# The decay rows of the attention scores, laid over 48 and 36 partitions, with the window row no longer stored twice

### What is the reference?

```python
def shared_kv(h, g_kv, w_kv, b_f):
    ...
    log_f = jax.nn.log_sigmoid(f_logit.astype(F32) + b_f.astype(F32))
    cum = jnp.cumsum(log_f, axis=1).transpose(0, 2, 1)      # 16 heads x 256 positions
    return k, v, cum

def fox_attention(q, k, v, cum):                            # 16 heads, 128-query blocks
    ...
        s = jnp.einsum('bhqd,bhkd->bhqk', q_i, k) * scale
        s = s + c_i[..., :, None] - cum[:, :, None, :]
        s = jnp.where(kpos[None, :] <= qpos[:, None], s, NEG_INF)
        p = jax.nn.softmax(s, axis=-1)
    ...

def mlstm_chunkwise(q, k, v, i_pre, f_pre):                 # 4 heads, layers 1 and 2
    ...
    Dlog = b[:, :, :, None, :] - b[:, :, None, :, :] + ig[:, :, None, :, :]
    ...
```

### What does the change do?

CNR becomes a tile of 256 columns in the place of CG (VectorE has read CG for the last time when it clears CNR), where before it was 384 columns over the constants that only the first two layers need. Its memset covers 48 partitions instead of 128, and one copy and one subtraction fill it instead of two each. In f_scores the row product comes behind the query-key product of its part of the bank, over 48 partitions; the one product of 384 columns becomes one of 256 and one of 128, which reads the first 128 columns again. In m_scores the row product goes over 36 partitions instead of 128, and the memset of GRR covers those 36.

```diff
--- before.py
+++ after.py
@@ -184,7 +184,6 @@
         RAW = [at(f"raw{i}", (KT, 128), o + 8 * kb * i) for i in range(RING)]; o += 8 * kb * RING
         WH = [at(f"wh{i}", (KT, 128), o + 8 * kb * i, F32R) for i in range(2)]; o += 16 * kb
         WL = [at(f"wl{i}", (KT, 128), o + 8 * kb * i, F32R) for i in range(2)]; o += 16 * kb
-        CST_AT = o
         CST = at("cst", (N_CST,), o); o += 4 * N_CST
         PRM = at("prm", (N_PRM,), o); o += (4 * N_PRM + 63) // 64 * 64
         MOD = at("mod", (12, 16), o); o += 768
@@ -301,7 +300,7 @@
         FE = [m(f"fe{i}", (T,), 82 + i) for i in range(2)]
         CG = m("cg", (T,), 84)
         CN = m("cn", (T,), 85)
-        CNR = at("cnr", (384,), CST_AT + 4 * NDIST, F32R)
+        CNR = m("cnr", (T,), 84, F32R)
         TF = [m(f"tf{i}", (384,), 86 + 1.5 * i) for i in range(2)]
         PF = [m(f"pf{i}", (384,), off) for i, off in enumerate((89, 90.5, 80))]
         c_keep = nc.dram_tensor("c_keep", (8, P, 2, 4, 256), F32, kind="Internal").ap()
@@ -572,8 +571,8 @@
                 e.wait_ge(s_grl, l + 1)
                 bank = claim(6)
                 e.wait_ge(s_pk, 1)
-                mm(bank[:, :], PK[:, h:h + 1].to_broadcast([P, 128]),
-                   GRR[:, :, :].rearrange("p a t -> p (a t)"), True, True).then_inc(s_rb, 1)
+                mm(bank[:, :], PK[0:36, h:h + 1].to_broadcast([36, 128]),
+                   GRR[0:36, :, :].rearrange("p a t -> p (a t)"), True, True).then_inc(s_rb, 1)
                 release[6] = (s_ee, c + 1)
                 bank = claim(7)
                 e.wait_ge(s_qk, 8 * l + 2 * h + 2)
@@ -806,9 +805,11 @@
                 bank = claim(b)
                 e.wait_ge(s_ev, J_FOX + h + 1)
                 e.wait_ge(s_fd, 2)
-                mm(bank[:, 0:384], PK[:, h:h + 1].to_broadcast([P, 128]), CNR[:, :], True, False)
-                mm(bank[:, 0:256], QF[:, h, 128:256], KF[:, h, :], False, False)
-                mm(bank[:, 256:384], QF[:, h, 0:128], KF[:, h, 0:128], False, True).then_inc(s_fs, 1)
+                row = PK[0:48, h:h + 1].to_broadcast([48, 128])
+                mm(bank[:, 0:256], QF[:, h, 128:256], KF[:, h, :], True, False)
+                mm(bank[:, 0:256], row, CNR[0:48, :], False, True)
+                mm(bank[:, 256:384], QF[:, h, 0:128], KF[:, h, 0:128], True, False)
+                mm(bank[:, 256:384], row, CNR[0:48, 0:128], False, True).then_inc(s_fs, 1)
                 release[b] = (s_fm, h + 1)
 
             def f_turned(h):
@@ -2206,11 +2207,9 @@
                 settled(stt(cg, cg, 0.0, cn, ALU.min, ALU.subtract))
                 settled(e.tensor_tensor_scan(cn, ONES[0:16, :], cg, 0.0, ALU.mult, ALU.add))
                 settled(ts(cn, cn, -(128.0 ** 0.5), None, ALU.mult))
-                settled(e.memset(CNR[:, :].bitcast(F32), 0.0))
-                e.tensor_copy(CNR[0:16, 0:256], cn)
-                settled(e.tensor_copy(CNR[0:16, 256:384], cn[:, 0:128]))
-                tt(CNR[32:48, 0:256], cn, CNR[0:16, 0:256].bitcast(F32), ALU.subtract)
-                tt(CNR[32:48, 256:384], cn[:, 0:128], CNR[0:16, 256:384].bitcast(F32), ALU.subtract).then_inc(s_fd, 1)
+                settled(e.memset(CNR[0:48, :].bitcast(F32), 0.0))
+                settled(e.tensor_copy(CNR[0:16, :], cn))
+                tt(CNR[32:48, :], cn, CNR[0:16, :].bitcast(F32), ALU.subtract).then_inc(s_fd, 1)
 
             def v_turned(v):
                 e.wait_ge(s_kt, v + 1)
@@ -2307,7 +2306,7 @@
             e.memset(ONES[:, :], 1.0).then_inc(s_one, 1)
             e.memset(TINY, 1e-30).then_inc(s_one, 1)
             e.memset(EPSC, EPS).then_inc(s_one, 1)
-            e.memset(GRR[:, :, :].bitcast(F32), 0.0).then_inc(s_one, 1)
+            e.memset(GRR[0:36, :, :].bitcast(F32), 0.0).then_inc(s_one, 1)
             for b in range(4):
                 e.wait_ge(s_ct0, b + 1)
                 q = slice(512 * b, 512 * b + 512)
```

### Where does the old version spend its time?

How to read it: one execution, slowest core, us unless ns; L and a number is a source line. 1 busy time by engine, 2 the same in 40 slices (tenths; PEclk the granted TensorE clock), 3 DMA queues, 4 the chain that set the end, 5 groups by cost and what they waited for, 6 DMA issues and landing times. The chain is left out here.

```text
span 3251.5 us, 49384 instructions
## 1 busy us (share of the span) xinstructions
PE 3097.4 (95%) x20306; PEld 2691.7 (83%) x20306; DVE 2512.2 (77%) x3122; ACT 1568.5 (48%) x2327; POOL 0.2 (0%) x4
## 2 busy tenths in 40 slices
PE   4899999999999999999999999999998899999998
PEld 3788778888888878888888888888887788888887
DVE  7998999798988788777887666778659677656765
ACT  2455654444444556765544444345443455434454
POOL 0000000000000000000000000000000000000000
PEclk7999999999999999999999999999999999999999
DMA  9777869898988645553687666776554553654453
GB/s 409 302 307 303 315 229 357 334 336 331 339 335 327 237 176 207 205 217 141 251 325 266 239 222 206 272 246 226 208 179 162 189 183 128 220 184 166 143 187 111
DMA packets 136976, 790.24 MB, mean 243 GB/s; under 512 B 20081, under 2 KB 38897, under 8 KB 46001
## 3 DMA queue, kind: packets, MB, share of 16 engines
q1 hardware_dynamic: 108002, 754.65, 62.6%
q10 hardware_dynamic: 28752, 32.45, 3.1%
HBM read 769.28 MB, written 17.76 MB: 242 GB/s over the span
## 5 line engine op out<-in xcount | busy, mean ns | idle before, releaser
L1517 DVE TENSOR_TENSOR wl<-raw,wh 128x2048 fp32r<-128x2048 f32 x479 | 1096.6, 2290 | 243.3 <-ACT wh L873 243.1
L395 PE MATMUL bk<-HX,wh 128*128 128x512 f32 x4592 | 1112.8, 395 | 1.9 <-issue 1.2
L395 PEld LDWEIGHTS bk<-HX,wh 128*128 128x128 f32 x4592 | 842.8, 188 | 174.1 <-issue 1.9
L873 ACT ACTIVATE wh<-raw 128x2048 fp32r<-128x2048 f32 x479 | 913.8, 1908 | 48.4 <-DMA raw<-in_w_in 26.9
L395 PEld LDWEIGHTS bk<-HX,wl 128*128 128x128 f32 x4592 | 571.4, 188 | 29.7 <-DVE wl L1517 6.8
L395 PE MATMUL bk<-HX,wl 128*128 128x256 f32 x4592 | 578.8, 278 | 2.9 <-DVE wl L1517 2.9
L395 PE MATMUL bk<-hb,wh 128*128 128x512 f32 x2048 | 492.7, 393 | 6.9 <-ACT hb L873 5.9
L1525 DVE SCALAR_TENSOR_TENSOR raw<-raw,cb 128x2048 f32<-128x2048 f32 x192 | 437.2, 2284 | 13.8 <-DMA raw<-in_w_ada 13.8
L395 PEld LDWEIGHTS bk<-hb,wh 128*128 128x128 f32 x2048 | 375.5, 188 | 83.3 <-ACT hb L873 6.7
L395 PEld LDWEIGHTS bk<-hb,wl 128*128 128x128 f32 x2048 | 256.3, 188 | 13.1 <-DVE wl L1517 2.7
L395 PE MATMUL bk<-hb,wl 128*128 128x256 f32 x2048 | 259.1, 279 | 1.4 <-DVE wl L1517 1.4
(11 more groups left out here) (277 smaller groups left out, 2680.0 us busy)
## 6 DMA issues: line engine op xcount, KB each, us to landing
raw<-in_w_ada SPq DMA_DIRECT2D x192, 1024.0 KB, 6.6
raw<-in_w_up SPq DMA_DIRECT2D x128, 1024.0 KB, 5.5
raw<-in_w_down SPq DMA_DIRECT2D x128, 1024.0 KB, 5.3
raw<-in_w_in SPq DMA_DIRECT2D x68, 1024.0 KB, 5.4
raw<-in_kv_w SPq DMA_DIRECT2D x33, 1024.0 KB, 4.8
raw<-in_w_out SPq DMA_DIRECT2D x32, 1024.0 KB, 5.0
raw<-in_s_w_in SPq DMA_DIRECT2D x32, 1024.0 KB, 4.8
raw<-in_fox_w_in SPq DMA_DIRECT2D x32, 1024.0 KB, 4.8
```

Source lines behind the costliest of these rows:

```text
L395: return e.matmul(o_, l_, r_, start=start, stop=stop, skip_group_check=True)
L873: return e.activation(o_, i_, f, **kw)
L1517: return e.tensor_tensor(o_, a_, b_, op)
```

### What were the times without the change?

| | before |
|---|---|
| median of 3 runs | 3246.94 us (3245.94 to 3253.25) |
| the profiled execution's own time | 3253.25 us |
| span of the profile | 3251.5 us |
| TensorE busy | 3097.4 us (95%) |
| VectorE busy | 2512.2 us (77%) |
| ScalarE busy | 1568.5 us (48%) |

### What was predicted before the run?

TensorE was taken to bound the kernel where the change acts. 3246.9 us plus 1.5 us for half-exposed added weight loads, with 0 for all else, gave 3248.4 us, range 3243 to 3255 us.

### Did it help?

The edit cost 0.63% of the run time.

The changed kernel took 3266.35 us (median of 4 runs, 3263.66 to 3271.54), the kernel before 3247.36 us beside it (4 runs, 3245.94 to 3253.25): 19 us between the medians. The ratio is 1.0063, with a 95% interval of 1.0048 to 1.0078: slower by 20 us (16 to 25 us). Five more executions of the changed kernel are on record, 3268.23 to 3276.19 us; the median of all nine is 3268.43 us. The span of the profiled execution went from 3251.5 to 3265.3 us, by 13.8 us; the profiled execution of before was the slowest of its four.

What follows compares the result with a forecast made beforehand.

Steps and rivals of the forecast that it cites:

- What bounds the stretch: Where the sixteen heads are scored, TensorE is busy 116.00 of 116.00 us, so only what it gains or loses counts.
- The split into two row products: In f_scores, one more product and one more 0.190 us weight load per head, half of the load exposed: +1.5 us.
- Fewer rows cost nothing: In scoring a head, the row product's columns stay 384, so its 0.17 us stays; fewer rows add nothing.
- The row products of m_scores: First two layers: eight products (median 475 ns) keep 512 columns and one load each; 36 rows instead of 128 change nothing.
- The shorter work on VectorE is worth nothing: Gate rows: a memset (0.38 us), a copy (0.21 us) and a subtraction shrink or go; beside a full TensorE worth 0.
- The other side: Slower: alternating products over 128 and 48 rows exposes four loads a head, 12.2 us, giving 3259 us; chance of slower 0.12.

### Why was the prediction wrong?

The measured time, 3266.35 us, lies 18 us above the 3248.4 us predicted, and above the range.

**What bounds the stretch: right.** The prediction said that only what TensorE gains or loses counts where the heads are scored, since it is busy there without a break. After the change TensorE was still busy 116.00 of 116.00 us from 2944 to 3060 us, with fewer products done, and the stretch from the layer ahead to the product behind the scores grew by as much (12.4 us) as the sixteen heads did (12.3 us).

**The split into two row products: right in size, by a guess.** It was to add one product and one load a head, half of the load exposed, +1.5 us in all. With the split and the new order kept but the rows put back to 128, the sixteen heads took 109.47 us where the kernel before took 107.98 us, 1.5 us more; with 96 rows 108.76 us, 0.8 us more. The half was a guess between 0 and 3.0 us, and what of this is the load no run here shows. The 0.74 us that the prediction read for a head holds for the second and third heads alone; from the fourth on the kernel before takes 0.83 or 0.84 us.

**Fewer rows cost nothing: this is the step that failed.** The prediction priced a row product by its columns and let the count of rows fall from 128 to 48 and 36 for free. The main cause of the measured loss is that in each head's scores TensorE now goes from 128 rows to 48 and back twice, between products that before followed each other without a stop. The sixteen heads, with the slabs between, took 120.31 us instead of 107.98 us, and 10.8 us of these 12.3 us went away when the rows alone were put back to 128. With 96 rows instead of 48 and 36, all else as in the change, the scores of a head took 0.83 us where the change took 1.50 us; with the two 48-row products put next to each other, so that two changes of the row count were left instead of four, 1.12 us, and the sixteen heads 114.91 us. That makes about 0.17 us for each change, and shows that neither idle rows as such nor the short products are the main cost. Of the mechanism, the trace shows that the load for a product behind such a change starts no earlier than the product itself (2959.85 and 2959.85 us), where loads before ran ahead under the running product. The Trainium skill, TensorEngine Tiling (Array Packing), Key Properties, states that changing the tiling mode drains TensorE. The 0.17 us a change, and its absence with 96 rows, agree, if the products over 48 rows run in another mode than those over 128, which is inferred. How the 0.17 us divides between the tail of the product ahead and the load behind, no run here shows.

**The row products of m_scores: the same step, smaller.** The prediction expected nothing of the 36 rows. Around the first of the eight, the stretch from the transposes ahead of it to the next slab went from 1.02 to 1.41 us; 8 x 0.4 = 3.2 us is the estimate for all. In the traces the last of the eight came on average 2.4 us later after the first than with 128 or 96 rows. In the time it can't be told from nothing: with 36 rows in m_scores as the only edit the kernel took 1.0001 times as long as before, with an interval of 0.9992 to 1.0011.

**The shorter work on VectorE is worth nothing: not contradicted.** Clearing and filling the gate rows got shorter while TensorE was busy 20.00 of 20.00 us. With the rows of the products put back to 128 the kernel took 1.0013 times as long as before (1.0003 to 1.0022), so the dropped copy and subtraction and the shorter tile bought nothing that shows.

**The other side was named, and priced near what the scores of the heads lost, in part by luck.** As the strongest way to a slower kernel the prediction had that alternating products over 128 and 48 rows could expose four loads a head, 4 x 0.19 x 16 = 12.2 us, and so 3259 us. In the traces the sixteen heads lost 12.3 us, but about 11 us of it with the changes of rows and the rest with the split; that the sums meet so closely is luck. The same price was not put on the row products of m_scores, and the measured time is 7 us above 3259 us. What was wrong was to leave this way outside the range, which ended at 3255 us. That such a change has a price could have been seen beforehand: the kernel before already goes from products of other shapes to the 64-row products of the windowed attention's scores, and its trace shows the loads standing still there. TensorE's weight loads of the kernel before around one of them, the idle time before the load in brackets:

```profile
1354.69 0.63 PEld L395 LDWEIGHTS bk<-ta,va 128*64 128x64 f32 x8
1355.49 0.73 PEld L395 LDWEIGHTS bk<-ka,qa 64*128 64x128 f32 x8 [0.17 <-issue]
1356.34 3.51 PEld L395 LDWEIGHTS bk<-HX,wh 128*128 128x128 f32 x16
```

**What stays open.** The scores of the heads (12.4 us from the layer ahead to the product behind) and the mLSTM row products (2.4 us) make 15 us, and the measured ratio stands for 20 us, 16 to 25 by its interval. The two profiles differ by 13.8 us alone, and the profiled execution of before was 6 us above its median. The kernel before had medians of 3247.4, 3251.0 and 3251.9 us in the three comparisons; against the 34 executions of the later two (median 3251.2 us) the nine of the changed kernel (median 3268.4 us) are 17 us longer. The parts do not add up to the whole either: the change without the 36 rows in m_scores gave a ratio of 1.0041 and those 36 rows alone 1.0001, the whole change 1.0063, with intervals wide enough to hide the difference. And with half of the changes in the heads' scores the kernel still took 1.0047 times as long as before, where its trace says that some 6 us came back. So the few us that are left are within what moves the same kernel: in the four traces with 128 or 96 rows in m_scores, the product ahead of the FoX layer from which its stretch is counted starts anywhere from 2643.4 to 2646.4 us. Nothing in the traces places them.

### What carries over to other kernels?

Narrowing a product to the partitions that hold data saved nothing here (the scores of a head took 0.83 us over 96 rows and over 128), and over 48 rows it cost about 0.17 us at each border to a full product; where between 96 and 48 rows the cost sets in, no run here shows. Where narrow products are wanted, put them next to each other, so that they share two borders, or leave the zero rows in. And before a changed shape is called free, look in the trace for a place where the kernel already alternates such shapes: an idle time put down to "issue" in front of a weight load, on an engine that is otherwise full, is a sign of the price, though not its size (6.3 us in the changed kernel, where the changes of rows cost some 13 us).

### What did the runs show of the hardware that had not been expected?

- A change between products of 128 rows and of 48 rows cost TensorE about 0.17 us on average over both directions (5.5 us for 32, 10.9 us for 64), at a granted clock of 1.00 (2.4 GHz) in that stretch; between 128 and 96 rows it cost nothing that shows (0.83 us a head with either).
- Such stops are counted as busy: TensorE showed 116.00 of 116.00 us busy with 629 products where it had done 687. The count of products in a window tells what the busy share does not.
- Two 48-row products one behind the other took 0.37 us up to the next slab's start, and their two weight loads 0.29 us together where one alone lasts 0.18 us: within one shape the second load still starts under the first product.
